# RWKV scan: token-indexed buffers of odd heads on the opposite half of the partitions

### Which function is being tuned?

```python
def rwkv7_scan(r, w, k, v, a, b, s0):
    # S_t = S_{t-1} diag(w_t) + (S_{t-1} a_t) b_t^T + v_t k_t^T, o_t = S_t r_t
    # r, w, k, v, a, b: (B, T, H, N); s0: (B, H, N_value, N_key)
    def step(S, inp):
        rt, wt, kt, vt, at, bt = inp
        sa = jnp.einsum('bhvk,bhk->bhv', S, at)
        S = S * wt[:, :, None, :] + sa[..., None] * bt[:, :, None, :] + vt[..., None] * kt[:, :, None, :]
        return S, jnp.einsum('bhvk,bhk->bhv', S, rt)
    S, o = lax.scan(step, s0, time_major(r, w, k, v, a, b))
    return jnp.moveaxis(o, 0, 1), S
```

### What was edited?

Buffers indexed by tokens (masked products, turned copies, u, y) hold head (a, q) on half q when a is even and on the other half when a is odd; buffers indexed by features keep half q. A product between the two then reads one half and writes the other for odd a. Odd heads go to a second PSUM bank, so most results are in pairs of banks. Products of tokens with tokens or features with features stay on the diagonal. The order of the steps in a pass is changed with it, and the diff's other lines are the same renaming of banks and semaphores in ScalarE's and VectorE's lists.

```diff
-        qt2, trb2, b_tok2 = ([room.take(FT, CH) for _ in range(2)] for _ in range(3))
-        tak_t, trk_t, k_tok, v_tok = (room.take(FT, CH) for _ in range(4))
+        qt2, trb2, trk2, v_tok2 = ([room.take(FT, CH) for _ in range(2)] for _ in range(4))
+        bk_tok2 = [room.take(2, FT, CH) for _ in range(2)]
+        tak_t = room.take(FT, CH)
...
-        Z_B, D_B, O_B, C_B = 0, 1, 2, 3
+        ZD_B, O_B, C_B, V_B, T_B = 0, 2, 4, 5, 6
+        Z_AT, D_AT_B = 0, 4 * CH
...
+        def token_half(a, q):
+            return q_half(q ^ (a & 1))
+
+        def in_pair(b, at, rows, a, n=CH):
+            c = at + (a // 2) * n
+            return bank[b + (a & 1)][rows, c:c + n]
...
-        def per_head_sum(pe, b, lhsT, rhs, first=False, last=False):
-
+        def to_tokens(pe, b, at, lhsT, rhs, start=True, stop=True):
             for a in range(FT):
                 for q in range(2):
                     r = q_half(q)
-                    mm = pe.matmul(bank[b][r, a * CH:(a + 1) * CH], lhsT[r, a, :], rhs[r, a, :], start=(first and a == 0),
-                                   stop=(last and a == FT - 1), skip_group_check=True)
+                    mm = pe.matmul(in_pair(b, at, token_half(a, q), a), lhsT[r, a, :], rhs(a, q), start=start, stop=stop, skip_group_check=not (start and stop))
+            return mm
+
+        def to_features(pe, b, at, lhsT, rhs, first=False, last=False):
+            for a in range(FT):
+                for q in range(2):
+                    r = token_half(a, q)
+                    mm = pe.matmul(in_pair(b, at, q_half(q), a), lhsT[r, a, :], rhs[r, a, :], start=(first and a < 2),
+                                   stop=(last and a >= FT - 2), skip_group_check=True)
+            return mm
+
+        def in_place(pe, b, at, lhsT, rhs, first=False):
+            for a in range(FT):
+                for q in range(2):
+                    r = q_half(q)
+                    mm = pe.matmul(in_pair(b, at, r, a), lhsT[r, a, :], rhs[r, a, :], start=(first and a < 2), stop=False, skip_group_check=True)
             return mm
 
         def with_both(pe, b, x, ar):
             for a in range(FT):
                 for q in range(2):
                     r = q_half(q)
-                    mm = pe.matmul(bank[b + a // 4][r, (a % 4) * 2 * CH:(a % 4 + 1) * 2 * CH].rearrange("p (e t) -> p e t", e=2), x[r, a, :],
+                    mm = pe.matmul(in_pair(b, 0, token_half(a, q), a, 2 * CH).rearrange("p (e t) -> p e t", e=2), x[r, a, :],
                                    ar[r, a, :, :], start=True, stop=True)
             return mm
+
+        def turn_tokens(pe, b, at, x):
+            return to_tokens(pe, b, at, x, lambda a, q: eye2[q])
...
-                per_head_sum(pe, Z_B, chunk(H, i), state(i), last=True).then_inc(S["r_z_done"], 1)
-                per_head_sum(pe, O_B, state(i), chunk(B2, i))
+                pe.wait_ge(S["r_z_begun"], n)
+                to_tokens(pe, ZD_B, Z_AT, chunk(H, i), lambda a, q: st[q_half(q), a, :], start=False).then_inc(S["r_z_done"], 1)
...
-                per_head(pe, 4, chunk(H, i + 1), chunk(XN, i + 1)).then_inc(S["r_t_done"], 1)
                 if i >= 1:
                     pe.wait_ge(S["r_oc"], i)
-                with_both(pe, 6, chunk(XN, i + 1), ar_of(i + 1)).then_inc(S["r_tb_done"], 1)
+                to_tokens(pe, T_B, 0, chunk(H, i + 1), lambda a, q: chunk(XN, i + 1)[q_half(q), a, :])
+                turn_tokens(pe, T_B, 4 * CH, chunk(B4, i + 1)).then_inc(S["r_tv_done"], 1)
+                if i >= 1:
+                    pe.wait_ge(S["r_o"], i)
+                with_both(pe, O_B, chunk(XN, i + 1), ar_of(i + 1)).then_inc(S["r_tb_done"], 1)
...
-                turn_heads(pe, 5, chunk(XN, i + 1)).then_inc(S["r_b_turned"], 1)
+                turn_tokens(pe, ZD_B, 0, chunk(XN, i + 1))
+                turn_tokens(pe, ZD_B, 4 * CH, chunk(B3, i + 1)).then_inc(S["r_bk_turned"], 1)
+                pe.wait_ge(S["r_n_low"], m)
+                pe.wait_ge(S["r_v_tok"], m)
                 pe.wait_ge(S["r_t1"], m)
-                pe.wait_ge(S["r_n_low"], m)
-                turn_heads(pe, 4, chunk(B3, i + 1)).then_inc(S["r_k_turned"], 1)
+                pe.wait_ge(S["r_a1"], m)
+                per_head(pe, 6, t1, a1)
+                per_head(pe, 7, a1, t1).then_inc(S["r_sq2"], 1)
             if cur:
                 pe.wait_ge(S["r_u0"], n)
                 per_head(pe, C_B, gt, u0_s).then_inc(S["r_h1_done"], 1)
                 if not nxt:
                     d_steps(pe, 0, 0, 2, 4)
             if nxt:
-                pe.wait_ge(S["r_a1"], m)
                 pe.wait_ge(S["r_trb"], m)
-                per_head(pe, 6, t1, a1)
-                per_head(pe, 7, a1, t1).then_inc(S["r_sq2"], 1)
+                with_both(pe, O_B, chunk(B3, i + 1), ar_of(i + 1)).then_inc(S["r_tk_done"], 1)
             if cur:
                 pe.wait_ge(S["r_y1"], n)
                 per_head(pe, C_B, gt, y_s).then_inc(S["r_h2_done"], 1)
                 if not nxt:
                     d_steps(pe, 0, 0, 4, 6)
             if nxt:
-                pe.wait_ge(S["r_b_tok"], m)
-                pe.wait_ge(S["r_k_tok"], m)
-                with_both(pe, 4, chunk(B3, i + 1), ar_of(i + 1)).then_inc(S["r_tk_done"], 1)
+                pe.wait_ge(S["r_a2t2"], m)
+                per_head(pe, 6, a2t2[:, 1], a2t2[:, 0])
+                per_head(pe, 7, a2t2[:, 0], a2t2[:, 1]).then_inc(S["r_sq4"], 1)
+                pe.wait_ge(S["r_qt1"], m)
+                if i >= 1:
+                    pe.wait_ge(S["r_ln_var"], i)
+                per_head(pe, V_B, a2t2[:, 1], qt_n).then_inc(S["r_q2_done"], 1)
             if cur:
                 pe.wait_ge(S["r_y2"], n)
                 per_head(pe, C_B, gt, y_s).then_inc(S["r_h3_done"], 1)
                 if not nxt:
                     d_steps(pe, 0, 0, 6, 8)
             if nxt:
-                pe.wait_ge(S["r_a2t2"], m)
-                per_head(pe, 6, a2t2[:, 1], a2t2[:, 0])
-                per_head(pe, 7, a2t2[:, 0], a2t2[:, 1]).then_inc(S["r_sq4"], 1)
-                pe.wait_ge(S["r_qt1"], m)
-                pe.wait_ge(S["r_tak"], m)
-                pe.wait_ge(S["r_trk"], m)
-                per_head(pe, 4, a2t2[:, 1], qt_n).then_inc(S["r_q2_done"], 1)
-            if cur:
-                pe.wait_ge(S["r_u"], n)
-                per_head_sum(pe, D_B, b_c, u_s, last=True).then_inc(S["r_d_done"], 1)
-            if nxt:
-                turn_heads(pe, 5, chunk(B4, i + 1)).then_inc(S["r_v_turned"], 1)
-            if cur:
-                per_head_sum(pe, O_B, u_s, trb_c, last=True).then_inc(S["r_o_done"], 1)
-            if nxt:
                 pe.wait_ge(S["r_a4"], m)
                 pe.wait_ge(S["r_t4"], m)
                 per_head(pe, 6, a4, t4).then_inc(S["r_sq8"], 1)
                 pe.wait_ge(S["r_qt2"], m)
                 per_head(pe, 7, t4, qt_n).then_inc(S["r_q3_done"], 1)
-                pe.wait_ge(S["r_v_tok"], m)
-                per_head_sum(pe, Z_B, tak_t, v_tok, first=True)
+            if cur:
+                if nxt:
+                    pe.wait_ge(S["r_tak"], m)
+                    pe.wait_ge(S["r_trk"], m)
+                in_place(pe, O_B, 0, st, chunk(B2, i), first=True).then_inc(S["r_o_begun"], 1)
+                if nxt:
+                    pe.wait_ge(S["r_bk_tok"], m)
+                to_features(pe, ZD_B, D_AT_B, k_c, v_c, first=True)
+                pe.wait_ge(S["r_o_begun"], n)
+                to_features(pe, O_B, 0, v_c, trk_c)
+                pe.wait_ge(S["r_u"], n)
+                to_features(pe, ZD_B, D_AT_B, b_c, u_s, last=True).then_inc(S["r_d_done"], 1)
+                to_features(pe, O_B, 0, u_s, trb_c, last=True).then_inc(S["r_o_done"], 1)
+            if nxt:
+                pe.wait_ge(S["r_t8"], m)
+                pe.wait_ge(S["r_qt3"], m)
+                per_head(pe, V_B, t8, qt_n).then_inc(S["r_q4_done"], 1)
                 if cur:
                     pe.wait_ge(S["r_st0"], n)
-                per_head_sum(pe, D_B, k_tok, v_tok, first=True)
-                pe.wait_ge(S["r_t8"], m)
-                pe.wait_ge(S["r_qt3"], m)
-                per_head(pe, 4, t8, qt_n).then_inc(S["r_q4_done"], 1)
-                if cur:
-                    pe.wait_ge(S["r_o"], n)
-                per_head_sum(pe, O_B, v_tok, trk_t, first=True)
+                else:
+                    pe.wait_ge(S["r_bk_tok"], m)
+                    pe.wait_ge(S["r_tak"], m)
+                in_place(pe, ZD_B, Z_AT, tak_t, v_n, first=True).then_inc(S["r_z_begun"], 1)
             if cur:
                 pe.wait_ge(S["r_o"], n)
                 pe.matmul(bank[mean_bank(i)], head_ones[:, :], flat2(o_c), start=True, stop=True).then_inc(S["r_mean"], 1)
                 pe.wait_ge(S["r_qt4"], m)
                 per_head(pe, C_B, n_low, qt_n).then_inc(S["r_gt_done"], 1)
...
+            if nxt:
+                act.wait_ge(S["r_n_low"], m)
+                act.wait_ge(S["r_t1"], m)
```

(119 more changed lines are left out.)

### What did one profiled run look like?

The page is one execution under the profiler, slowest core; times in us unless marked ns, Lnnn a source line. Parts: engine busy times, 40 slices in busy tenths (PEclk is TensorE's granted clock), DMA queues, the critical chain, the costliest instruction groups (busy, mean ns, idle before and its releaser), DMA issues. The chain is left out here.

```text
span 1548.5 us, 35857 instructions
## 1 busy us (share of the span) xinstructions
PE 1417.5 (92%) x16169; PEld 1182.6 (76%) x16169; DVE 645.5 (42%) x960; ACT 574.4 (37%) x807; POOL 150.5 (10%) x265
## 2 busy tenths in 40 slices
PE   3999999897999999799999989999999499999991
PEld 3999999887999899699999979998888233333330
DVE  4333333573465666434544546532332322222225
ACT  4445554321666576324335354433422200000002
POOL 1000000100210011000000000000000123333320
PEclk8899999998999999899999999999998599999996
DMA  4232332401232223300000052562213689999944
GB/s 162 59 93 82 92 86 83 103 2 36 82 99 84 84 84 99 108 4 11 4 4 4 4 176 85 177 181 82 82 55 123 254 349 398 395 389 376 360 177 181
DMA packets 168270, 205.56 MB, mean 133 GB/s; under 512 B 24477, under 2 KB 148086, under 8 KB 155574
## 3 DMA queue, kind: packets, MB, share of 16 engines
q1 hardware_dynamic: 152722, 187.72, 35.1%
q0 software_dynamic: 15088, 15.46, 3.0%
q10 hardware_dynamic: 308, 0.09, 0.0%
HBM read 242.55 MB, written 27.23 MB: 174 GB/s over the span
## 5 line engine op out<-in xcount | busy, mean ns | idle before, releaser
L273 PE MATMUL ps<-rounded,w_hi 128*128 128x272 f32 (+1 forms) x1200 | 351.5, 293 | 23.6 <-DVE w_lo L262 16.6
L274 PE MATMUL ps<-rounded,w_hi 128*128 128x272 f32 (+1 forms) x1200 | 349.3, 291 | 0.0
L275 PE MATMUL ps<-rounded,w_lo 128*128 128x272 f32 (+1 forms) x1200 | 348.3, 290 | 0.0
L273 PEld LDWEIGHTS ps<-rounded,w_hi 128*128 128x128 f32 (+1 forms) x1200 | 227.7, 190 | 30.8 <-issue 30.2
L275 PEld LDWEIGHTS ps<-rounded,w_lo 128*128 128x128 f32 (+1 forms) x1200 | 227.3, 189 | 0.3
L274 PEld LDWEIGHTS ps<-rounded,w_hi 128*128 128x128 f32 (+1 forms) x1200 | 226.9, 189 | 0.6
L262 DVE TENSOR_TENSOR w_lo<-ring,w_hi 128x1024 fp32r<-128x1024 f32 (+1 forms) x75 | 90.7, 1214 | 179.4 <-ACT w_hi L257 179.4
L257 ACT CAST w_hi<-ring 128x1024 fp32r<-128x1024 f32 (+1 forms) x75 | 77.6, 1037 | 143.5 <-DMA ring<-in_w_in 143.5
L1498 PE MATMUL ps<-rounded,d_high 128*128 128x272 f32 x384 | 114.3, 298 | 3.5 <-DVE rounded L1418 2.6
L1499 PE MATMUL ps<-rounded,d_high 128*128 128x272 f32 x384 | 112.2, 292 | 0.0
L1500 PE MATMUL ps<-rounded,d_low 128*128 128x272 f32 x384 | 112.0, 292 | 0.0
(11 more groups left out here) (412 smaller groups left out, 2310.3 us busy)
## 6 DMA issues: line engine op xcount, KB each, us to landing
ring<-in_w_in SPq DMA_DIRECT2D x74, 512.0 KB, 3.7
arena<-in_expert_w_gate SPq DMA_DIRECT2D x32, 1024.0 KB, 7.9
arena<-in_expert_w_up SPq DMA_DIRECT2D x32, 1024.0 KB, 10.3
arena<-in_expert_w_down SPq DMA_DIRECT2D x32, 1024.0 KB, 10.4
arena<-in_w_out SPq DMA_DIRECT2D x8, 512.0 KB, 4.0
arena<-in_wk_x SPq DMA_DIRECT2D x8, 512.0 KB, 3.9
arena<-in_wv_x SPq DMA_DIRECT2D x8, 512.0 KB, 3.9
arena<-in_wq_x SPq DMA_DIRECT2D x8, 512.0 KB, 3.9
```

The costliest lines, as they stand in the source:

```text
L273: pe.matmul(out, w_hi[j][:, k, 0:m], xh, start=(k == 0), stop=False)
L274: pe.matmul(out, w_hi[j][:, k, 0:m], xl, start=False, stop=False)
L275: mm = pe.matmul(out, w_lo[j][:, k, 0:m], xh, start=False, stop=(k == FT - 1))
```

### How long did it take before?

| what | value |
|---|---|
| median of 3 runs | 1549.63 us (1546.21 to 1550.65) |
| the profiled execution's own time, and its span | 1550.33 us, 1548.5 us |
| mean granted TensorE clock | 0.96 of full speed |
| TensorE busy | 1417.5 us, 92% |
| VectorE, ScalarE busy | 645.5 us (42%), 574.4 us (37%) |
| stretch 731 to 756 us (scan): TensorE, VectorE, ScalarE busy | 25.00, 12.28, 8.89 of 25 us, granted clock 1.00 |
| stretch 833 to 858 us (scan) | 25.00, 11.15, 10.54 of 25 us, granted clock 1.00 |

### What was expected?

TensorE was taken to bound the scan at 28.3 us a pass; 3.0 to 5.0 us saved less 1 to 2 us of waits gave about 2.6 us, times nine 24 us: 1526 us, between 1511 and 1546.

### Did it help?

Faster: a run takes 0.84% less time than it did.

The changed kernel takes 1535.88 us, median of four runs (1532.60 to 1538.07), against 1548.92 us (1546.21 to 1550.65) for the kernel before, run beside it: ratio 0.9916, 95% interval 0.9891 to 0.9940, so 13 us faster. The profiled execution took 1538.07 us, with a span of 1536.2 us.

The account below looks back on a forecast made before the run.

Parts of the forecast that it names:

- Concurrency of the corners: TensorE's products in the scan: four corners run side by side, a wide set falling from 1.77 to about 0.95 us.
- a limit of issue: Narrow sets in the scan: issue may bind first, at 17 to 24 ns, so 0.55 to 0.77 us instead of 0.93.
- The saving: TensorE per scan pass: 2 x 0.8 for wide sets plus 9 x 0.16 to 0.38 for narrow, 3.0 to 5.0 us.
- The waits: TensorE per scan pass: 1 to 2 us waiting, the third power's addition being queued behind the state update.
- the second addition: One of the things TensorE was expected to wait for, within the 1 to 2 us a pass.
- the variance and the squares: Steps of a scan pass TensorE was expected to wait for, within the 1 to 2 us a pass.
- The argument for a slower kernel: Corners sharing array rows or PSUM columns take turns; sets stay 0.93 and 1.77 us, waits add 0.4: 1554 us; slower 0.07.
- Net 2.6 us, times nine: Whole scan: saving less waits leaves about 2.6 us a pass, times nine passes, 24 us.
- What comes after: Stages behind the scan: paced by TensorE, so the end moves by as much as the scan gains.

### Why the prediction held, and where its sum went wrong

The forecast was 1526 us, between 1511 and 1546, faster with a chance of 0.84; measured was 1535.88 us. The direction and the cause were right: the four corners carry the whole gain; the size, 13 us, was about half of the 24 us forecast. With every product put back on two corners and the new order kept, the kernel took 1570.21 us, 34 us more than the changed kernel and 20 us more than the one before.

**Concurrency of the corners.** The forecast took them to run side by side, so that a set of wide products would fall from 1.77 to about 0.95 us; it measured 0.88. For narrow sets it feared a limit of issue at 17 to 24 ns and put 0.55 to 0.77 us; they measured 0.47 us, 14.7 ns an instruction. The saving was forecast at 3.0 to 5.0 us a pass; it is 9 x 0.46 + 2 x 0.89 = 5.9 us. The Trainium skill, in "TensorEngine Tiling (Array Packing)", section "Key Properties", says that different tiles can run their weight loads and matmuls in parallel; the trace agrees, 29 ns an instruction on two corners and 14.7 ns on four. The Trainium skill, in "TensorE: Matmul & The Clock Gate", section "Wait — 56ns, not 53.3ns?", says that the distance from start to start never falls below about 25 ns; an estimate from that page, 32 x 25 ns, would have left the narrow sets at 0.80 us. The 14.7 ns of this trace differ, and the measurement decides.

**The waits.** Forecast were 1 to 2 us a pass, above all for the third power's addition, queued behind the state update. That was the right place and too small a size: an ordinary pass fell from 28.32 to 25.59 us on average, 2.7 us of the 5.9, so 3.2 us were given back. The largest single piece is the 1.7 to 1.8 us that TensorE waits for that addition; a wait of about 0.5 us for the second addition is the other that had been named, and for the variance and the squares an ordinary pass does not wait. Most of this is the price of the new order: with every product on two corners it made an ordinary pass 2.2 us longer, 30.48 us instead of 28.32. The argument for a slower kernel, corners that take turns with 0.4 us of new waits a pass, had that price far too low (and nine times 0.4 us would have been 1553 us, not 1554); it fell because the corners did run side by side. With the state update moved behind the third power's addition and the output's, the kernel took 1520.92 us, 15 us less. Of that the five ordinary passes brought 5.7 us, the two long ones 6.5 us and the last pass 2.7 us, by the profiled execution.

**Net 2.6 us, times nine: the step that failed.** The net of an ordinary pass came out right, 2.7 us, but by luck: two errors cancelled, more saved and more lost. And of the eight passes from one sum over heads to the next only five are such ordinary ones. They and the way to the first sum give 17.1 us. The other three do not save, they lose 4.4 us together:

- The second and the seventh pass took 29.93 and 30.76 us instead of 29.25 and 29.58. TensorE, which the kernel before kept busy without a gap, now stands idle in every pass, and in these two its clock fell from 2.4 to 1.2 GHz: the granted clock is 0.79 of full speed from 744 to 752 us and 0.50 from 876 to 880 us, where it was 1.00 before. In the seventh the stops are of 2.45 and 1.21 us; they wait for nothing the profile shows and come in and just behind a DMA burst that the new trigger of the loads puts there; the forecast had no term for it. (The kernel before had one such stop, 1.04 us, with its burst.) With the loads started later that pass took 25.84 us, and a stop of 1.60 us appeared where the burst then was. With the state update moved, both passes ran at a granted clock of 1.00 and took 26.56 and 27.63 us, burst and stops included. In the seventh, idle time differed by 0.4 us and busy time by 2.7 us, in the second by 1.7 us each: by these figures, an estimate, the low clock cost 1.7 us in the second pass and 2.7 us in the seventh.
- The last pass took 19.58 us instead of 17.01, because the output's addition now stands behind the state update and a weight split on VectorE, and ScalarE's copy waits for it. With that addition ahead of both, in this pass alone, it took 16.90 us.

**What comes after.** That the stages behind the scan pass the gain on was right: the first product that needs the scan's whole output started at 925.40 us before and at 913.26 after, 12.1 us earlier, and the span is 12.3 us shorter.

The main cause of the 13 us, then: 5.9 us a pass of TensorE time saved by four corners, of which the new order turns more than half into waits; three passes, with a lower clock, stops at a burst of loads and a longer wait at the end, came out 4.4 us longer than before, where the forecast had each of them save 2.6 us.

Open is what the stops wait for; shown is only that they move with the burst. Open is also why the clock fell in those two passes and not in the ordinary ones, which have the same wait of 1.7 us. It is not bound to them: in the profiled executions of two of the other kernels that keep this wait, the one with the loads later and the one with the output's addition earlier in the last pass, the first pass, which takes 25.22 us at a granted clock of 1.00 in the changed kernel, took 27.70 and 27.90 us at 0.94. With the products on two corners again, waits of 0.46 and 1.27 us a pass left the clock at 1.00.

### What carries over to other kernels?

Where f32 products of 64x64 bound a stage, laying out the operands so that successive heads alternate over all four corners can halve their time, as here (0.93 to 0.47 us a set), with no fewer instructions. Then look at once at what the other engines' lists do between them: a queue that used to lie in the shadow of a full TensorE comes to light, and moving one block of it was worth as much again as the whole change. Sum a forecast pass by pass: passes that share their time with a burst of loads, run at a lower granted clock, or have another list of work, don't repeat the ordinary one.

### What did the runs show of the hardware?

- 64x64 products of 64 columns in f32, each with its weight load, start every 29 ns on two corners and every 14.7 ns on four; with 128 columns the set of 32 takes 1.77 and 0.88 us. Corners that share array rows or PSUM partitions do not slow each other here (their results lie in two different banks).
- TensorE stopped for 1.0 to 2.5 us on issue in or just behind a stretch in which the DMA engines were 0.87 or more busy with large loads. Not every such stretch has a stop: from 889 to 891 us of the changed kernel TensorE was busy throughout at a DMA share of 0.97. The stops moved with the loads, from 872 to 878 us to about 883 to 885 us, when these were started 10 us later.
- TensorE's granted clock fell to 0.50, its 1.2 GHz level, for some microseconds after it had stood idle: from about 746 to 749 us behind a wait of 1.73 us, and from about 876 to 882 us behind a stop of 2.45 us. Ordinary passes of the same kernel have the wait of 1.7 us too and stayed at 1.00. With one VectorE block moved, both passes that had fallen ran at 1.00, the seventh with two stops of 1.66 and 1.98 us in it.
- A lower clock came without DMA traffic too: the first pass of the kernel with the loads later ran at 0.94 with a DMA share of 0.02.
